# Rescheduling weight splits, the convolution branch's layer norm and the modulation sums in a two-block transformer kernel

**Profile.** The page is one execution under the profiler, slowest core; times in us unless marked ns, Lnnn a source line. Parts: engine busy times, 40 slices in busy tenths (PEclk is TensorE's granted clock), DMA queues, the critical chain, the costliest instruction groups (busy, mean ns, idle before and its releaser), DMA issues.

```text
span 1655.5 us, 24572 instructions
## 1 busy us (share of the span) xinstructions
PE 1593.4 (96%) x10537; PEld 1358.3 (82%) x10537; DVE 890.4 (54%) x1198; ACT 674.5 (41%) x974; POOL 215.2 (13%) x206
## 2 busy tenths in 40 slices
PE   7999999999999999978999999999998999999998
PEld 6976997998888988944677888888877975899998
DVE  4633664756554466977735333333337658465554
ACT  5536533444534434146723222221226227543433
POOL 3001000000000017970200000000001960000000
PEclk9999999999999999999999999999999989999999
DMA  9577557466565634373252333322244341355551
GB/s 291 154 244 240 164 174 251 152 197 193 164 203 179 199 101 138 102 229 103 14 140 77 102 103 102 102 86 92 89 140 136 98 149 52 103 178 181 186 181 65
DMA packets 228916, 242.18 MB, mean 146 GB/s; under 512 B 13064, under 2 KB 222440, under 8 KB 228808
## 3 DMA queue, kind: packets, MB, share of 16 engines
q1 hardware_dynamic: 226672, 238.03, 44.7%
q0 software_dynamic: 1600, 2.37, 2.2%
q10 hardware_dynamic: 536, 0.22, 0.1%
HBM read 239.55 MB, written 1.05 MB: 145 GB/s over the span
## 4 chain that ended last, share of the span: by engine, by line
PE 86%; DVE 8%; ACT 3%; DMA 1%; issue 1%; SPq 1%; DVEq 0%; ACTq 0%
PE bank L677 18%; PE bank L679 18%; PE bank L678 18%; PE bank L1817 4%; PE bank L1824 4%; PE bank L1823 3%; PE score_banks L1164 2%; PE score_banks L1892 2%; PE score_banks L1891 2%; PE score_banks L1890 2%; DVE small L1239 2%; PE bank L1198 2%; PE bank L1181 1%; DVE w_lo L666 1%; PE bank L750 1%
## 5 line engine op out<-in xcount | busy, mean ns | idle before, releaser
L666 DVE TENSOR_TENSOR w_lo<-raw,w_hi 128x2048 fp32r<-128x2048 f32 (+1 forms) x147 | 338.8, 2307 | 232.3 <-ACT w_hi L654 231.8
L677 PE MATMUL bank<-xn_hi,w_hi 128*128 128x256 f32 (+1 forms) x1232 | 406.5, 330 | 6.1 <-ACT proj L1640 3.5
L678 PE MATMUL bank<-xn_lo,w_hi 128*128 128x256 f32 (+1 forms) x1232 | 403.5, 328 | 0.0
L679 PE MATMUL bank<-xn_hi,w_lo 128*128 128x256 f32 (+1 forms) x1232 | 403.5, 328 | 0.0
L654 ACT ACTIVATE w_hi<-raw 128x2048 fp32r<-128x2048 f32 (+1 forms) x147 | 277.3, 1886 | 154.7 <-PE bank L679 97.9
L677 PEld LDWEIGHTS bank<-xn_hi,w_hi 128*128 128x128 f32 x1232 | 234.9, 191 | 28.2 <-issue 5.6
L678 PEld LDWEIGHTS bank<-xn_lo,w_hi 128*128 128x128 f32 x1232 | 235.0, 191 | 20.0
L679 PEld LDWEIGHTS bank<-xn_hi,w_lo 128*128 128x128 f32 x1232 | 234.8, 191 | 19.9
L677 PE MATMUL bank<-hid_hi,w_hi 128*128 128x256 f32 (+1 forms) x416 | 137.5, 331 | 2.6 <-DVE hid_lo L1722 1.9
L678 PE MATMUL bank<-hid_lo,w_hi 128*128 128x256 f32 (+1 forms) x416 | 136.4, 328 | 0.0
L679 PE MATMUL bank<-hid_hi,w_lo 128*128 128x256 f32 (+1 forms) x416 | 136.4, 328 | 0.0
(11 more groups left out here) (336 smaller groups left out, 2724.5 us busy)
## 6 DMA issues: line engine op xcount, KB each, us to landing
raw<-in_w_ada SPq DMA_DIRECT2D x48, 1024.0 KB, 5.4
raw<-in_w_in SPq DMA_DIRECT2D x30, 1024.0 KB, 6.1
raw<-in_w_gate SPq DMA_DIRECT2D x22, 1024.0 KB, 5.4
raw<-in_w_up SPq DMA_DIRECT2D x22, 1024.0 KB, 5.3
raw<-in_w_exp_up SPq DMA_DIRECT2D x16, 1024.0 KB, 7.6
raw<-in_w_exp_gate SPq DMA_DIRECT2D x16, 1024.0 KB, 9.6
raw<-in_w_exp_down SPq DMA_DIRECT2D x16, 1024.0 KB, 5.0
raw<-in_w_down SPq DMA_DIRECT2D x16, 1024.0 KB, 5.2
```

Of the source, the lines that this page charges most:

```text
L666: dve.tensor_tensor(w_lo[:, r % RAW_SLOTS, 0:k * cols], raw[:, r % RAW_SLOTS, 0:k * cols], w_hi[:, i % HIGH_SLOTS, 0:k * cols].bitcast(F32 ...
L677: pe.matmul(o, s_hi, m_hi, start=i == 0, stop=False)
L678: pe.matmul(o, s_hi, m_lo, start=False, stop=False)
L679: last = pe.matmul(o, s_lo, m_hi, start=False, stop=i == n - 1)
```

**Timings so far.**

| | before |
|---|---|
| time, median of 3 | 1657.22 us |
| profiled execution, its own time | 1657.22 us |
| span of that execution | 1655.5 us |
| TensorE (PE) busy | 1593.4 us, 96% |
| TensorE weight loads (PEld) busy | 1358.3 us, 82% |
| VectorE (DVE) busy | 890.4 us, 54% |
| ScalarE (ACT) busy | 674.5 us, 41% |
| GpSimd (POOL) busy | 215.2 us, 13% |
| mean granted TensorE clock | 0.988 |

**Computes.**

```python
for l in range(2):
    mx = silu(c) @ w_ada[l] + b_ada[l]; mc = silu(c_ctx) @ w_ada[l] + b_ada[l]   # shifts, scales, gates
    hx = modulate(rmsnorm(x, norm1_g[l]), sh1, sc1)
    hc = modulate(rmsnorm(ctx, norm1_g[l]), csh1, csc1)
    # project(h) = h @ w_in[l], cut into the inputs of four mixers
    y_a = window_gqa(...)                       # group "A", with attention sinks
    y_b = conformer_conv(ub, ...)               # depthwise conv, then silu(layernorm(h))
    y_c = diff_out(diff_attention_latent(...))  # group "C", rmsnorm per head ("subln")
    y_d = neighbourhood_attn(...)               # group "D"
    x = x + g1 * (concatenate([y_a, y_b, y_c, y_d]) @ w_out[l])
    x = x + g2 * swiglu(modulate(rmsnorm(x, norm2_g[l]), sh2, sc2))
    # layer 0 does the same for ctx; layer 1 does not need ctx any more
return rmsnorm(x, final_g)

def conformer_conv(u):                          # the part called "ln" in the kernel
    a, gate = split(u); h = depthwise_conv(a * sigmoid(gate)) + b_dw
    return silu(layernorm(h, ln_g, ln_b))
```

**Patch.** Five things move; the operations stay the same.

- `feed_third`: in layer 1, the split of the third `win2` tile is drawn at unit 8 of the 16 units of the wide norm on both engines (before at unit 4 on ScalarE and 6 on VectorE).
- The modulation sums are turned by TensorE and added by VectorE one step earlier (`i - 2` for `i - 3`), in all attention stages.
- `plan_layernorm` starts one step earlier (22 and 6 for 23 and 7), and the last "subln" of each layer takes its moment one step earlier (29 and 13 for 30 and 14). The sigmoid of the convolution branch, with the loads of ScalarE's function tables before and behind it, the SiLU product, the high copy and the low half move from steps `end - 4` to `end` to steps `end` and `end + 1`, which lie behind the attention loop.
- The third `wout2` tile's subtraction on VectorE moves from the last step (`left == -2`) to the step of the last unit (`left == 1`).
- With the last expert (e = 15), both engines draw not only `down` 15 but also the first `win2` tile. VectorE's separate feed behind the last expert goes.

```diff
--- before.py
+++ after.py
@@ -1067,8 +1067,8 @@
             last.then_inc(*spread.mark(name))
             pe_keep(pe, bank[6][:, :], 2 if name == ("n2", 0) else 1)
 
-        def feed_third(feed, eng, l, unit):
-            return lambda u: feed(eng, ("win2", l, W2_ORDER[2]), 0) if l == 1 and u == unit else None
+        def feed_third(feed, eng, l):
+            return lambda u: feed(eng, ("win2", l, W2_ORDER[2]), 0) if l == 1 and u == KC else None
 
         def dve_wide_scale(dve, name, fill=lambda u: None):
 
@@ -1169,7 +1169,7 @@
                             last = pe.matmul(score_bank(unit, s)[:, c0:c0 + width], left, right, start=False, stop=True,
                                              skip_group_check=True)
                     last.then_inc(*scores_ready.mark(unit["u"]))
-                pe_ada_turn_left(pe, i - 3)
+                pe_ada_turn_left(pe, i - 2)
                 if 2 <= i < len(units) + 2:
                     unit = units[i - 2]
                     nb = unit["subs"][0]["nk"] // P
@@ -1563,6 +1563,7 @@
                 act.wait_ge(*dve_misc.at(("shifted", name)))
                 act_tables(act, ACT_SIGMOID)
                 act.activation(x, d, ACT.Sigmoid).then_inc(*act_misc.mark(("silu", name)))
+                act_tables(act, ACT_EXP_LN)
 
             def silu(dve):
                 dve.wait_ge(*act_misc.at(("silu", name)))
@@ -1585,17 +1586,16 @@
             plan(l, "pe", step + 4, across)
             plan(l, "dve", step + 5, scale)
             plan(l, "dve", step + 6, shift)
-            plan(l, "act", end - 4, sigmoid)
-            plan(l, "dve", end - 2, silu)
-            plan(l, "act", end - 1, high)
-            plan(l, "act", end, lambda act: act_tables(act, ACT_EXP_LN))
-            plan(l, "dve", end, low)
+            plan(l, "act", end, sigmoid)
+            plan(l, "dve", end, silu)
+            plan(l, "act", end + 1, high)
+            plan(l, "dve", end + 1, low)
 
         plan_subln(0, 11, 1, 12)
-        plan_subln(0, 27, 0, 30)
-        plan_layernorm(0, 23)
-        plan_subln(1, 12, 0, 14)
-        plan_layernorm(1, 7)
+        plan_layernorm(0, 22)
+        plan_subln(0, 27, 0, 29)
+        plan_layernorm(1, 6)
+        plan_subln(1, 12, 0, 13)
 
         def finish_plan(l, engine, eng):
 
@@ -2564,7 +2564,7 @@
                     act_norm_high(act, ("n1", 0, 1))
                 if e < EXPERTS:
                     act_fed[0] = split_at["down", e]
-                    act_feed(act, ("down", e), 0)
+                    act_feed(act, ("down", e), 1 if e == EXPERTS - 1 else 0)
                 else:
                     act_feed(act, ("down", e - 1), 2)
             act_tables(act, ACT_EXP_LN)
@@ -2577,7 +2577,7 @@
                 if l == 1:
                     act_wide_guess(act, ("n1", 1))
                     act_ada(act, ada_planned(("norm", "n1", 1), 3))
-                act_wide_high(act, ("n1", l), feed_third(act_feed, act, l, 4))
+                act_wide_high(act, ("n1", l), feed_third(act_feed, act, l))
                 if l == 0:
                     act_ada(act, ada_planned(("norm", "n1", 0)))
                     act_final_guess(act)
@@ -2624,13 +2624,11 @@
         @block.vector
         def _(dve):
             def mix_fill(dve, l, i):
-                dve_ada(dve, ada_planned(("mix", l), i - 3))
+                dve_ada(dve, ada_planned(("mix", l), i - 2))
                 run_plan(l, "dve")(dve, i)
                 left = len(mix_units[l]) - i
-                if left in (7, 4):
+                if left in (7, 4, 1):
                     dve_feed(dve, ("wout2", l, 0), (7 - left) // 3)
-                if left == -2:
-                    dve_feed(dve, ("wout2", l, 0), 2)
 
             def amps(l, i):
 
@@ -2682,7 +2680,7 @@
             own.ready(dve.tensor_tensor(final_w, final_gain, final_gain, ALU.mult))
             own.ready(dve.tensor_scalar(final_w, final_w, EPS, 1.0 / D, ALU.add, ALU.mult))
             dve_router_weights(dve)
-            dve_attention(dve, fox_units, lambda i: dve_ada(dve, ada_planned("fox", i - 3)))
+            dve_attention(dve, fox_units, lambda i: dve_ada(dve, ada_planned("fox", i - 2)))
             dve_stick(dve)
             dve_feed(dve, ("xkv", 0))
             dve_norm_sum(dve, ("fox",))
@@ -2713,7 +2711,7 @@
                 own.ready(dve.tensor_scalar(lam[:, l:l + 1], lam[:, l:l + 1], -(0.8 - 0.6 * float(np.exp(-0.3 * l))), None,
                                             ALU.add))
             def cross_fill(dve, i):
-                dve_ada(dve, ada_planned("cross", i - 3))
+                dve_ada(dve, ada_planned("cross", i - 2))
                 if i >= 7:
                     dve_feed(dve, ("xo", 0), (i - 7) // 2)
 
@@ -2748,9 +2746,7 @@
                     dve_norm_low(dve, ("n1", 0, 1))
                 if e < EXPERTS:
                     dve_fed[0] = split_at["down", e]
-                    dve_feed(dve, ("down", e), 0)
-                else:
-                    dve_feed(dve, ("down", e - 1), 1)
+                    dve_feed(dve, ("down", e), 1 if e == EXPERTS - 1 else 0)
             for i in range(4):
                 x = xT[:, 2 * i:2 * i + 2, 0:S]
                 dve.wait_ge(*(moe_done.at(i) if i < 3 else tile_used.at(("down", EXPERTS - 1))))
@@ -2759,7 +2755,7 @@
 
             for l in range(LAYERS):
                 dve_feed(dve, ("win2", l, W2_ORDER[0]), 1)
-                dve_wide_scale(dve, ("n1", l), feed_third(dve_feed, dve, l, 6))
+                dve_wide_scale(dve, ("n1", l), feed_third(dve_feed, dve, l))
                 if l == 0:
                     dve_final(dve)
                 for place, j in enumerate(W2_ORDER):
```

**Forecast.** The prediction took TensorE (96% busy) as the bound, so only its waits count; 1.9 - 0.3 + 0.2 - 0.7 + 0.3 = +1.4 us gave 1658.6 us, range 1653.5 to 1663.0.

**After the run.** The edit cost 0.63% of the run time.

| | before | after |
|---|---|---|
| time, median | 1657.65 us | 1667.93 us |
| lowest to highest | 1656.69 to 1658.16 us | 1665.93 to 1669.54 us |
| ratio, 95% interval | | 1.0063 (1.004 to 1.0088) |
| profiled execution, its own time | 1657.22 us | 1663.33 us |
| its span | 1655.5 us | 1661.6 us |

The kernel became slower by about 10 us. Busy times hardly moved, so what came is waiting, lower clock, or both. The profiled execution of after is 4.6 us quicker than the median of after: its trace shows less than the typical loss.

What follows compares the result with a forecast made beforehand.

Steps and rivals of the forecast that it cites:

- the norm steps one step early: Attention loops of both layers: layer-norm steps one step earlier no longer share a step with a weight subtraction, -0.7 us together.
- the convolution branch's chain behind the attention loops: Mixing tails: 6.4 us to the low half against 5.3 in layer 0; net about -0.3, second layer +0.2 us.
- the early weight split at the experts' end: Last expert: one more 2.2 us subtraction ahead of the low half makes TensorE wait some 1.9 us, not given back.
- the relief: First layer's attention loop: table load (1.28) and sigmoid (1.06) leave it, so about 1.4 us comes back.
- the moved weight subtraction: First layer's mixing: the 2.20 us subtraction goes from the tail into the loop behind the last maximum, where most hides.
- The earlier turn of the modulation sums: Attention stages: TensorE waits for ScalarE's copy of the sums, +0.3 us.
- The third-tile feed: Wide norm: feed moves from first to second half, both before the same ScalarE drain, so 0 us.
- ScalarE's table load: First layer's mixing tail: the load follows the last group's copy and takes 1.3 us in the chain to the low half.
- The strongest way to the other side: Slower, about 1662.9 us: waits of 1.9, 1.1 and 0.3 add up, moved subtraction stalls TensorE 1.2 us per loop; chance 0.22.

**Why the prediction was wrong.**

The forecast was +1.4 us, 1658.6 us, no difference; measured were 1667.93 us and, in a second session, 1666.39 us against 1657.60 us, about 9 to 10 us slower. The main cause is not one thing but three delays in places where TensorE or VectorE had no slack: the norm steps one step early (about 4 us), the convolution branch's chain behind the attention loops (2.7 to 4.2 us in the traces, of which 1.5 to 3 us is low clock), and the early weight split at the experts' end (2 us). The forecast had the last in full, took the second as repaid, and had the first with the wrong sign. Taking one of them back at a time won, by the ratios, 4 to 6 us (starts) and 3 us (chain); the split alone cost 1.8 us.

- **"Starting the layer norm one step earlier keeps it out of the steps with a weight subtraction: -0.7 us for both layers."** This is the step that failed, with its sign. Starting layer norm and head norm one step earlier cost 2.9 us in layer 0 between the maxima of units 24 and 26 (8.1 to 11.0 us), gave back 1.1 us in the next two units and took 0.3 us in the last three: +2.1 us. In layer 1, units 8 to 15 took 32.7 us for 30.7: +2.0 us. Every kernel with the earlier starts showed both, none without. Taking only the starts back made the kernel 1.0029 of before instead of 1.0052 to 1.0063. I had looked at VectorE alone, and there the scaling did leave the step of the subtraction. But the variance, 1.88 us on TensorE, had been running while VectorE was busy with a 2.2 us subtraction; one step earlier it delayed scores for which VectorE sat idle (2.38 us). A pairing that cost the larger of the two now costs the sum. In layer 1 VectorE likewise waits at two units, 1.49 and 1.76 us, for scores behind a norm step of 0.98 us on TensorE.
- **"Moving the branch's sigmoid and what follows it behind the attention loop, and the third weight subtraction into the loop, nets -0.3 us in layer 0 and +0.2 us in layer 1."** Right in the chain, wrong in the relief; this step failed too. The chain behind the last product was forecast as 6.4 us and took 6.6. But of the 1.4 us that were to come back in the loop only 0.4 did: from the last maximum to the start of the projection, layer 0 took 9.62 us before and 9.25 with this part alone, where the chain ran over TensorE's own products. In the first profile of the whole change it took 9.62 again. There the moved weight subtraction, which was to hide, stands on the chain (2.19 us between two scalings of probabilities). From the last maximum to the last matmul of the projection's first tile it was 21.76 us before, 22.76 with this part alone, 23.1 to 24.6 in the whole change; in layer 1 17.67, 18.15 and 19.1.
- **Why parts that cost little alone cost more together.** With that part alone the kernel ran at 0.9996 of before; taking it out of the whole change won 3 us (1666.39 to 1663.35, by intervals that overlap). Three things bear on it. In layer 0 the earlier starts shorten the projection's stretch by 0.6 us (21.76 to 21.17) when the branch's low half is made inside the loop; behind the loop that gain is lost, and the stretch is 0.3 us longer than without the starts (23.09 for 22.76, both at full clock). In layer 1 the stretch is 1.4 us longer in the whole change than before, but both of its profiles have a short stretch at half clock there (0.51), which cost 1.5 us where two kernels can be compared with the same wait of 2.2 us and the same instructions (19.65 with it, 18.15 without). So that 1.4 us is, by this estimate, the clock's. And the mean granted clock over all executions was 0.9882 with this part alone, 0.9870 and 0.9876 before, and 0.9846 and 0.9858 in the whole change. From these means, an estimate: the clock took about 2 us less than before with this part alone and 3 to 4 us more in the whole change. What sets that is open. Taking the part out did not raise the mean clock (0.984), so its longer chain is not shown to lower it. The Trainium skill's page "TensorE: Matmul & The Clock Gate" (Part 1) says that TensorE's default state is throttled and that activity releases it. No run here tests whether a wait causes any of the low stretches: the same instructions, behind the same wait of 2.4 us, ran in 24.25 and 24.57 us with one and in 23.09 us without.
- **"The early split at the experts' end makes TensorE wait 1.9 us."** Right. TensorE waited 1.8 us in every kernel that had it; alone it made the kernel 1.001 of before.
- **"The earlier turn of the modulation sums costs 0.3 us."** Right in effect. TensorE's waits for ScalarE's copy rose from 0.5 to 6.1 us in the whole change, the largest new entry in the list of waits, and to 5.2 us with the turn alone, which yet gave 0.9997. In their place the 1.9 us wait of the layer norm's mean for VectorE's addition went, and part of the waits for VectorE's scaled probabilities. The mean granted clock of the turn's executions was 0.985, lower than before, so a small gain may lie under it.
- **"The third-tile feed is worth 0."** Right: with it taken back the change stood at 1.006, with it at 1.0052, within their intervals. So no worth of it shows; one of 1 us would not.
- **"ScalarE's table load costs 1.3 us each."** Right: 1.28 us in the chain. It began 0.01 us behind the copy before it, and the sigmoid 0.02 us behind the load. The Trainium skill's page "ScalarE: Activation LUTs" (section "What ACT_TABLE_LOAD costs") gives 1283 ns for the load and about 1380 ns of drain beside it, for every switch to another set. The load agrees with the trace (1.28 us); the drain did not appear there, and the measurement decides.

The strongest way to the other side that the forecast named was 1662.9 us, by the longer waits adding up. It pointed the right way, but half of its reason did not come: it had the moved subtraction stall TensorE 1.2 us in each loop, and with that part alone the loop's end was 0.4 us shorter in layer 0 and unchanged in layer 1. It lacked the 4 us of the starts.

What the traces of before and of the whole change hold: experts 2.0, starts 2.1 and 2.0, last maximum to projection 1.3 to 2.8 and 1.4, in sum 8.8 to 10.3 us. Two smaller entries come beside them: units 4 to 8 of layer 1 took 12.56 us for 11.54, both at full clock (+1.0, from the turn and the starts), and units 22 to 24 of layer 0 took 10.31 us for 11.16, each with one stretch at half clock (-0.8; 9.74 with the turn alone). Against the sum stands above all the clock of the profiled execution of before. Units 0 to 4 of layer 1 took 14.17 us there, part of it at half clock (0.50 to 0.51 in windows of 5 us from 1355 to 1365 us), and 10.20 us in the whole change. That is the main reason why the two profiles are only 6.1 us apart. The kernel with the early split alone and the whole change without turn and starts had the same 14.17 us, the other eight profiles 10.20. There is one trace of before, so whether the typical execution of before has that dip is open. The mean granted clock over all executions was 0.987 before and 0.985 with the change, so a part of the loss is low clock that these traces do not place.

**What to carry to other kernels.**

When a piece of work is moved by one step in a software pipeline, ask on every engine what it ran beside, not only what it will now stand beside: a 1.9 us piece on TensorE that hid behind a 2.2 us piece on VectorE adds to the time once they fall into different steps (+2.9 us over two units here, 1.1 of it given back behind them). A list of waits names where an engine stood still, not what the time costs: 4.7 us of new waits came with the earlier turn alone and cost nothing here, and a cost of 4 us appeared in no single new entry. Compare the distance between the same two events in both traces, unit by unit; and do not add up parts measured alone when they feed the same deadline. Where a difference of 1 to 3 us is in question, put the granted clock beside every stretch that is compared.

**What the runs showed of the hardware.**

Executions of one kernel on one chip scattered by several us with the mean granted clock: 31 executions of the kernel before lay between 1655.86 and 1662.92 us, with the slowest at 0.981 to 0.983 and most at 0.988. Ten executions of the changed kernel lay between 1663.33 us (0.988) and 1673.13 us (0.981). In the traces the low clock comes in short stretches at 0.50 to 0.51 of full speed whose places differ between kernels and between executions. A profile of one execution can therefore sit 4 us from the median without any instruction being different. At the end of layer 1 one such stretch made 18.15 us into 19.65 us, behind the same wait of 2.2 us in both kernels.
